# Sample columns joined to the last prompt columns in the input projections, and two convolution pieces of a channel chunk back to back

### What does this kernel compute?

```python
z = h @ w_in + b_in                                    # (B, T, 2560)
a_val, a_gate, g_b, g_c, b_val = jnp.split(
    z, [D_A, 2 * D_A, 2 * D_A + D_B, 2 * D_A + 2 * D_B], axis=-1)
u = a_val * jax.nn.sigmoid(a_gate)
ua, new_ctx_a = causal_depthwise(ctx_a, u, w_dw_a)     # 31 taps
ua = jax.nn.silu(layer_norm(ua + b_dw_a, ln_conv_g, ln_conv_b))
v = g_c * b_val
vb, new_ctx_b = causal_depthwise(ctx_b, v, w_dw_b)     # 3 taps
ub = g_b * vb
out = jnp.concatenate([ua, ub], axis=-1) @ w_o + b_o
```

### What was edited?

In the last part of the second block, the 512 prompt columns and the 16 sample columns are now taken as two groups of 264 columns; the second holds 248 prompt columns and the 16 sample columns, and its result is evicted by VectorE in two instructions. The tokens that order readers and writers are split in halves for V, U and catB. In the list of pieces, both D pieces of the chunk before now stand in one closure behind both A pieces, followed by an empty closure that keeps the credit; before, one D piece stood behind each A piece. D of the last chunk stays as it was.

```diff
             def gs(p):
-                return [((2 * b + p) * 512, 512)] + ([(2048, NS)] if b == 1 and p == 1 else [])
+                tok0 = (2 * b + p) * 512
+                if b == 1 and p == 1:
+                    return [(tok0, 264, ((0, 264, 0),)), (tok0 + 264, 264, ((0, 248, 264), (248, NS, None)))]
+                return [(tok0, 512, ((0, 512, 0),))]
+
+            def halves(name, o, m, p=None):
+                return [(name, h) if p is None else (name, p, h) for h in range(2) if (o < 264 if h == 0 else o + m > 264)]
...
-                for (tok0, n) in gs(p):
+                for (tok0, n, pieces) in gs(p):
                     b1, b2, q = cb5(), cb5(), sgmr()
                     proj(s1, tok0, n, b1)
                     proj(s2, tok0, n, b2)
...
-                    dst, wt = (V[:, 2:514], "V") if n == 512 else (VSb[:, ch, :], ("VS", ch))
-                    P.op("dve", lambda e, n=n, b2=b2, q=q, dst=dst: e.scalar_tensor_tensor(
-                        out=dst, in0=bank(b2, n), scalar=cc(C_BIN + 16 + ch), in1=sgm[:, q, :n], op0=ALU.add, op1=ALU.mult),
-                        reads=pst(b2) + [("sgm", q), "cst"] + MC, writes=[wt])
+                    for (lo, m, o) in pieces:
+                        dst, wt = (VSb[:, ch, :], [("VS", ch)]) if o is None else (V[:, 2 + o:2 + o + m], halves("V", o, m))
+                        P.op("dve", lambda e, lo=lo, m=m, b2=b2, q=q, dst=dst: e.scalar_tensor_tensor(
+                            out=dst, in0=ps[:, b2 * 512 + lo:b2 * 512 + lo + m], scalar=cc(C_BIN + 16 + ch),
+                            in1=sgm[:, q, lo:lo + m], op0=ALU.add, op1=ALU.mult),
+                            reads=pst(b2) + [("sgm", q), "cst"] + MC, writes=wt)
...
-                out.append(a0)
+                out += [a0, a1]
                 if ch:
-                    out.append(lambda ch=ch: tD(ch - 1, 0))
-                out.append(a1)
-                if ch:
-                    out.append(lambda ch=ch: tD(ch - 1, 1))
+                    out += [lambda ch=ch: [tD(ch - 1, p) for p in range(2)], lambda: None]
                 out += [b0, g0, b1, g1]
```

More of the change, by code:

```diff
@@ L721, in tB @@
                         reads=pst(b1) + ["cst"] + MC, writes=[("sgm", q)])
-                    dst, wt = (V[:, 2:514], "V") if n == 512 else (VSb[:, ch, :], ("VS", ch))
-                    P.op("dve", lambda e, n=n, b2=b2, q=q, dst=dst: e.scalar_tensor_tensor(
-                        out=dst, in0=bank(b2, n), scalar=cc(C_BIN + 16 + ch), in1=sgm[:, q, :n], op0=ALU.add, op1=ALU.mult),
-                        reads=pst(b2) + [("sgm", q), "cst"] + MC, writes=[wt])
+                    for (lo, m, o) in pieces:
[4 more added lines that the diff above has]
+                            reads=pst(b2) + [("sgm", q), "cst"] + MC, writes=wt)
                 wb = C_WB + ch * KB
-                rv = ["V", "Vh", "cst"] + MC
+                rv = [("V", 0), ("V", 1), "Vh", "cst"] + MC
                 P.op("dve", lambda e: e.tensor_scalar(out=accB[:, :], in0=V[:, 0:512], scalar1=cc(wb),
@@ L734, in tB @@
                 P.op("dve", lambda e: e.tensor_copy(out=haloV[:, ch, :], in_=V[:, 512:514]),
-                     reads=["V"] + MC, writes=[("haloV", ch)])
+                     reads=[("V", 1)] + MC, writes=[("haloV", ch)])
                 if has_s(p):
@@ L761, in tA @@
                          reads=[("sgm", q)] + MC, writes=[("sgm", q)])
[L762 to L770, removed]
+                    for (lo, m, o) in pieces:
+                        dst, wt = (USb[:, ch, :], [("US", ch)]) if o is None else (U[:, p, 30 + o:30 + o + m], halves("U", o, m, p))
+                        P.op("dve", lambda e, lo=lo, m=m, b2=b2, q=q, dst=dst: e.scalar_tensor_tensor(
+                            out=dst, in0=ps[:, b2 * 512 + lo:b2 * 512 + lo + m], scalar=cc(C_BIN + ch),
+                            in1=sgm[:, q, lo:lo + m], op0=ALU.add, op1=ALU.mult),
+                            reads=pst(b2) + [("sgm", q), "cst"] + MC, writes=wt)
+                        if has_s(p) and o == 264:
+                            P.op("dve", lambda e, b2=b2, q=q: e.scalar_tensor_tensor(
+                                out=lastU[:, ch, :], in0=ps[:, b2 * 512 + 218:b2 * 512 + 248], scalar=cc(C_BIN + ch),
+                                in1=sgm[:, q, 218:248], op0=ALU.add, op1=ALU.mult),
+                                reads=pst(b2) + [("sgm", q), "cst"] + MC, writes=[("lastU", ch)])
@@ L771, in tA @@
                 P.op("dve", lambda e: e.tensor_copy(out=haloU[:, ch, :], in_=U[:, p, 512:542]),
-                     reads=[("U", p)] + MC, writes=[("haloU", ch)])
+                     reads=[("U", p, 1)] + MC, writes=[("haloU", ch)])
                 P.op("sp", lambda e: e.dma_start(out=uscr[p], in_=U[:, p, :]),
-                     reads=[("U", p), ("Uh", p), ("Uz", p)] + MC, writes=[("uscr", p)], dma="us_%d" % p)
+                     reads=[("U", p, 0), ("U", p, 1), ("Uh", p), ("Uz", p)] + MC, writes=[("uscr", p)], dma="us_%d" % p)
@@ L782, in tG @@
             def tG(ch, p, s1):
-                for (tok0, n) in gs(p):
+                for (tok0, n, pieces) in gs(p):
                     bk = cb5()
                     proj(s1, tok0, n, bk)
[L786 to L794, removed]
+                    for (lo, m, o) in pieces:
+                        if o is not None:
+                            dst, wt = catB[:, p, ch, o:o + m], halves("catB", o, m, (p, ch))
+                            a, rt = accB[:, o:o + m], ["accB", "RM7"] + MC
+                        else:
+                            dst, wt = catS[:, 4 + ch, :], [("catS", 4 + ch)]
+                            a, rt = accBS[:, ch, :], [("accBS", ch)] + MC
+                        P.op("dve", lambda e, lo=lo, m=m, bk=bk, dst=dst, a=a: e.scalar_tensor_tensor(
+                            out=dst, in0=ps[:, bk * 512 + lo:bk * 512 + lo + m], scalar=cc(C_BIN + 8 + ch), in1=a,
+                            op0=ALU.add, op1=ALU.mult),
+                            reads=pst(bk) + ["cst"] + rt, writes=wt)
             def tD0(ch):
@@ L961, in S3 @@
                 rt = [("catS", k) for k in range(8)] if t == 16 else \
-                    [("catA", k, t % 4) for k in range(4)] + [("catB", par, k) for k in range(4)]
+                    [("catA", k, t % 4) for k in range(4)] + [("catB", (par, k), h) for k in range(4) for h in range(2)]
                 P.op("pe", peq if t == 16 else pe, reads=rt + [("wo", q) for q in range(4)] + (["RM7"] + WR if t < 16 else []), writes=pst(4, 2))
```

### What does the profiler show before the change?

How to read it: one execution, slowest core, us unless ns; L and a number is a source line. 1 busy time by engine, 2 the same in 40 slices (tenths; PEclk the granted TensorE clock), 3 DMA queues, 4 the chain that set the end, 5 groups by cost and what they waited for, 6 DMA issues and landing times.

```text
span 1209.2 us, 19878 instructions; the slowest of 8 cores (1206.8 to 1209.2 us)
## 1 busy us (share of the span) xinstructions
PE 1195.0 (99%) x7230; PEld 631.6 (52%) x7230; DVE 539.5 (45%) x893; ACT 239.4 (20%) x427; POOL 197.2 (16%) x310
## 2 busy tenths in 40 slices
PE   7999999999999999999999999999999999999997
PEld 4544444455555566655444444455444466666444
DVE  1213226653433465717854434364736532222356
ACT  1111110121122234311021122235320011111000
POOL 1111102310100013312210100113312110000111
PEclk9999999999999999999999999999999999999999
DMA  9798876766756538995245756438994344443032
GB/s 138 115 214 134 150 137 152 149 145 114 121 99 111 128 71 166 198 222 148 93 119 105 118 100 129 101 88 168 192 187 148 105 99 78 84 70 88 21 110 105
DMA packets 61680, 151.75 MB, mean 125 GB/s; under 512 B 7760, under 2 KB 21392, under 8 KB 61568
## 3 DMA queue, kind: packets, MB, share of 16 engines
q0 software_dynamic: 32192, 80.26, 43.2%
q1 hardware_dynamic: 29392, 70.22, 18.3%
HBM read 202.79 MB, written 28.70 MB: 191 GB/s over the span
## 4 chain that ended last, share of the span: by engine, by line
PE 98%; DMA 1%; DVE 0%; issue 0%; DVEq 0%; ACT 0%; POOL 0%; ACTq 0%; POOLq 0%
PE ps L554 51%; PE ps L618 24%; PE ps L706 12%; PE ps L958 5%; PE ps L810 2%; PE ps L429 1%; DMA sb_ring<-wgu 1%; PE ps L636 1%; PE ps L927 1%; PE ps L896 1%; PE ps L624 0%; PE ps L1153 0%; DVEq L166 0%; ACT sb_mv L514 0%; PE ps L950 0%
## 5 line engine op out<-in xcount | busy, mean ns | idle before, releaser
L554 PE MATMUL ps<-sb_xB,sb_ring 128*128 128x352 bf16 (+1 forms) x2112 | 320.1, 310 | 0.0
L554 PE MATMUL ps<-sb_xA,sb_ring 128*128 128x512 bf16 (+1 forms) x1472 | 312.7, 371 | 4.3 <-DMA sb_ring<-wgu 3.8
L561 DVE TENSOR_TENSOR sb_hT<-sb_sg,ps 128x352 bf16<-128x352 f32 (+3 forms) x224 | 129.0, 576 | 413.1 <-PE ps L554 399.3
L618 PE MATMUL ps<-sb_RW,sb_hT 128*128 128x512 bf16 x1364 | 297.0, 379 | 0.0
L554 PEld LDWEIGHTS ps<-sb_xB,sb_ring 128*128 128x128 bf16 x2112 | 205.6, 98 | 108.7 <-issue 3.4
L554 PEld LDWEIGHTS ps<-sb_xA,sb_ring 128*128 128x128 bf16 x1472 | 142.7, 98 | 160.5 <-issue 7.4
L618 PEld LDWEIGHTS ps<-sb_RW,sb_hT 128*128 128x128 bf16 x1364 | 132.8, 98 | 158.2 <-issue 0.2
L559 ACT ACTIVATE sb_sg<-ps 128x352 f32<-128x352 f32 (+3 forms) x224 | 113.7, 507 | 494.9 <-PE ps L554 447.0
L367 POOL DMA_DIRECT2D sb_ring<-wgu x88 | 48.7, 554 | 468.0 <-PE ps L554 442.1
L451 DVE SCALAR_TENSOR_TENSOR sb_xr<-sb_xr,ps 128x1024 f32<-128x1024 f32 x47 | 57.3, 1219 | 99.1 <-PE ps L618 75.8
L459 POOL TENSOR_SCALAR sb_mv<-sb_mv 128x1 f32<-128x1 f32 (+1 forms) x50 | 43.8, 875 | 352.4 <-DVE sb_mv L457 352.4
(11 more groups left out here) (94 smaller groups left out, 610.5 us busy)
## 6 DMA issues: line engine op xcount, KB each, us to landing
sb_ring<-wgu POOLq DMA_DIRECT2D x88, 512.0 KB, 7.7
sb_RW<-wd POOLq DMA_DIRECT2D x33, 512.0 KB, 13.2
sb_wring<-win POOLq DMA_DIRECT2D x40, 256.0 KB, 6.1
sb_RW<-uscr SPq DMA_DIRECT2D x64, 135.0 KB, 7.3
sb_xr<-xp SPq DMA_DIRECT2D x16, 512.0 KB, 9.2
x1s<-sb_xr SPq DMA_DIRECT2D x16, 512.0 KB, 3.8
sb_xr<-x1s SPq DMA_DIRECT2D x16, 512.0 KB, 10.3
x2s<-sb_xr SPq DMA_DIRECT2D x16, 512.0 KB, 8.6
```

The lines of the kernel that those rows point to most:

```text
L554: ins = e.matmul(bank(bk, n), lhsT=ring[:, s, c:c + 128], rhs=xcol(k, tok0, n), start=(k == 0), stop=(k == KC - 1))
L561: P.op("dve", lambda e: e.tensor_tensor(out=hT[:, f, l0:l0 + n], in0=sg[:, q, :n], in1=bank(bu, n), op=ALU.mult), reads=[("sg", q)] + pst( ...
L618: ins = e.matmul(ps[:n, (yb + h) * 512:(yb + h + 1) * 512], lhsT=hT[:, f, l0:l0 + n], rhs=wd[:, f, h * 512:(h + 1) * 512], start=(f == 0), ...
```

### How fast was the old version?

| | |
|---|---|
| median of three timed runs | 1211.81 us (1210.76 to 1212.04) |
| the profiled execution's own time | 1210.81 us |
| its span, slowest core | 1209.2 us |
| spans of the 8 cores | 1206.8 to 1209.2 us |
| TensorE (PE) busy | 1195.0 us, 99% |
| VectorE (DVE) busy | 539.5 us, 45% |
| ScalarE (ACT) busy | 239.4 us, 20% |
| GpSimd (POOL) busy | 197.2 us, 16% |

### Did it help?

The edit hardly moved the run time (-0.33%).

The changed kernel takes 1207.14 us, the median of seven runs, against 1211.05 us for the kernel before, run beside it. The ratio is 0.9967, with a 95% interval of 0.9956 to 0.9977: 4.0 us less (0.0033 x 1211), and clear of noise. One of the seven, 1239.21 us, ran with a lower granted clock on one die, and such runs are left out of every ratio here. The forecast was 1208.0 us, within 1206.0 to 1210.5.

The account below looks back on a forecast made before the run. The prediction took TensorE's own stream to set the end, with 98% of the chain that ended last. Its terms, 2.6 + 1.2 = 3.8 us off 1211.8, gave 1208.0 us, between 1206.0 and 1210.5.

Parts of the forecast that it names:

- the sample columns joined to prompt columns: Second block's mixer: 0.26 us less per A and per B piece, 0.13 us per G piece, 2.6 us over four chunks.
- convolution pieces back to back: D pieces, both blocks: going in and out costs about 0.20 us, saved six times by pairing in chunks 0 to 2: 1.2 us.
- the absence of a wait: Mixer stage: nothing TensorE waits for shows up, and VectorE's third eviction per joined A or B piece was waited for by nothing.
- a 264-column matmul: Joined input projections: about 112.6 ns each, estimated at 0.42 ns per column, so 32 take 3.60 us in place of 3.86.
- The way to the other side: Six pairs, four joined chunks: TensorE waits about 1 us each, 10 us against 3.8 saved, about 1218 us; slower: 0.05.

### Why was the prediction right?

The prediction said 3.8 us less, in two terms, both on TensorE's stream: 2.6 us for the sample columns joined to prompt columns, and 1.2 us for convolution pieces back to back. Both terms, their places and the absence of a wait hold.

**The main cause: 160 matmuls of 16 columns cost TensorE 25 ns each, where 16 columns of a wide matmul cost 6.7 ns (0.42 ns a column); with the 528 columns cut into two wide matmuls, the pair costs 225 ns instead of 241.** In the second block's mixer, where the sample columns are projected, an A piece (gate and value of the 31-tap group, two weight slices) went from 3.86 us to 3.60 us from start to start and a G piece (one weight slice) from 1.94 us to 1.80 us. The G piece before (eight matmuls of 512 columns and eight of 16; a row prints its first shape) and the start of the group behind it:

```profile
686.14 2.08 PE L706 MATMUL ps<-sb_xB,sb_wring 128*128 128x512 bf16 x16
688.08 3.61 PE L554 MATMUL ps<-sb_xA,sb_ring 128*128 128x512 bf16 x16
```

With the joining alone this mixer, from its first input projection to its first output projection, took 172.33 us instead of 174.89 us, 2.56 us less, where the prediction had 2.6; the whole kernel took 0.9981 of its time (0.9970 to 0.9991).

The prediction priced a 264-column matmul, of which there was no row, at 112.6 ns on the line through the 352- and 512-column rows. Measured: 3.60 us / 32 = 112.5 ns. Kernels with the cut moved, otherwise as changed, show the two parts of that price, a line and a floor:

| columns of the two matmuls | A piece, us | per pair, ns (A piece / 16) |
|---|---|---|
| 512 + 16 (before) | 3.86 | 241 |
| 496 + 32 | 3.75 | 234 |
| 464 + 64 | 3.59 | 224 |
| 264 + 264 (the change) | 3.60 | 225 |

Where both matmuls are above the floor, the cut doesn't matter. With 32 columns part of the loss is still there: 496 columns cost 209 ns on the line, which leaves 25 ns for 32 columns, what 16 columns cost before. With 464 columns at 196 ns, 64 columns are left with 28 to 29 ns, on the line again. The starts of single matmuls in the traces say the same: 25 ns apart at 16 and at 32 columns, 29 ns at 64. The Trainium skill, page "TensorE: Matmul & The Clock Gate", section "Back-to-back issue gap", gives N / 2.4 + 2.5 ns at the full clock and a floor of about 25 ns for 1 to 64 columns, but it calls the formula that of an isolated matmul and puts a stream of pairs of weight load and matmul at about 131 ns for 512 columns. The traces, which are of such a stream, agree with the formula (112.5 ns for 264 columns by both, and 216 ns for 512, not 131) and with the floor at 16 and 32 columns (25 ns), but not at 64 (29 ns, the formula again).

The rival was that the 16-column matmuls were expensive because a weight load, whose record lasts 98 ns, had no time to hide. But 464 + 64 columns, whose 64-column matmuls follow each other in 29 ns, each with a weight load of its own, lost nothing against 264 + 264. What makes the floor, the weight load or the matmul's own issue, isn't settled by these runs: every matmul here has a weight load of its own.

**The second cause: six visits less to the four column groups of 32, at about 0.22 us each.** A visit is a run of matmuls of the 31-tap convolution (one D piece, or two back to back), for which the rows show the array as 128*32 instead of 128*128. The prediction read 0.20 us from one visit: 0.08 us of the group ahead and 0.12 us in the D piece. Pairing the pieces took 0.67 us off the first block's mixer, which has no sample columns, and 172.33 - 171.67 = 0.66 us off the second's, together 1.33 us where the prediction had 1.2. With the new order kept but each D piece in a closure of its own, so that a feed-forward group of full-width matmuls comes between them again, the first block's mixer took 174.74 us, as before the change (174.75 us). So it is the visits that cost, and neither the place of the D pieces nor their inputs. The trace shows the same in the weight loads of the convolution: the first of a visit follows a group of another shape. The answer for the convolution's line, with the idle time before its weight loads (us, times), before:

```profile
L810 PEld LDWEIGHTS ps<-sb_RW,sb_dgb x512: 92/97/97, 295.7 to 777.6; 128*32 128x32 bf16 x171
...
its engine sat idle before it (us, times) until:
  issue: 5.0, 15
```

and after:

```profile
L822 PEld LDWEIGHTS ps<-sb_RW,sb_dgb x512: 92/97/98, 301.0 to 773.4; 128*32 128x32 bf16 x171
...
its engine sat idle before it (us, times) until:
  issue: 3.3, 10
```

The occasions count the visits: 15 are noted for 16 visits before and 10 for 10 after; with the joining alone it was 5.2 us on 16 occasions, with the D pieces in closures of their own 5.0 us on 15. The 0.33 us an occasion is a mean, and not the price: single records show 0.42 us of idle time behind a 512-column matmul, 0.29 us behind 352 columns and 0.03 us behind 16 (the sixteenth visit before, too short to be noted). What is common to them is that the first weight load of a visit starts only with its own matmul, 1 to 2 ns ahead of it, while within a stream a weight load starts with the matmul before. The price is read from TensorE's starts: the first convolution matmul starts 0.31 us after a 512-column matmul instead of 0.22, and 0.24 us after a 352-column one instead of 0.15, so 0.09 us going in; in the visit and behind it 0.13 us more are lost, together 0.22 us. The Trainium skill, page "TensorEngine Tiling (Array Packing)", section "Key Properties", says that changing the tiling mode drains TensorE. The trace fits that, with no weight load ahead of the change and 0.22 us there and back, but no run shows that a drain is the reason.

**The way to the other side didn't happen.** The prediction's strongest way to a slower kernel was that two D pieces at once, or A pieces closer together, make TensorE wait 1 us for a PSUM bank or for the convolution's input, ten times in all. TensorE was busy for 171.59 of 171.67 us in the second block's mixer and for all 174.08 us in the first's. VectorE's 12 further evictions (the prediction named those of A and B; G has one as well) cost 2.06 us of an engine that was busy for 75.06 of 171.67 us there.

**The sum.** 0.67 + 3.22 = 3.89 us in the two mixers, 4.0 us (2.8 to 5.3) by the ratio of the runs; the forecast was 3.8. That the median is 0.9 us under the forecast time comes mostly from the base: the three runs before the forecast had a median of 1211.81 us, all seven 1211.05 us.

### What carries over to other kernels?

Where TensorE is busy without a gap, price a narrow matmul by the start-to-start time of a run of them, not by its columns; here 16 and 32 columns paid the floor and 64 didn't (2.6 ns plus 0.42 ns a column reaches 25 ns at about 53 columns, an estimate), and moving 48 columns over from the wide neighbour got it all back, without an even cut. Count how often the stream changes the array's shape, and let the pieces of one shape follow each other where buffers allow. A gain of this size (0.3%) shows best in stage lengths from start to start, which agreed with the expected ones to 0.1 us in all four experiments, while the interval of the timed ratio is some 2.5 us wide.

### What did the runs show of the hardware that was not expected?

The records of 98 ns for a weight load don't show how closely weight loads can follow each other. In the second block's mixer the same 1156 weight loads are busy for 81.46 us before and for 93.53 us after, though the stage became shorter: with 16-column matmuls, each with weights of its own, 25 ns apart, the records overlap each other, and with 264 columns, 112.5 ns apart, they stand alone. With the cut at 464 + 64 columns the 480 weight loads of the input projections there were busy for 37.2 us, against 46.9 us with 264 + 264, and the mixer took as long.
